# Resorting the first stage: other load queues, x normalised in halves, turned in groups of four, gate tiles as b b a a

## The diff under test

1. **Loads.** SP issues the halves of x first, then blocks 0 and 1, then the three loads of convolution weights (rows_loaded), then block 2, and then ten loads (later_loaded): the nine small ones that ACT had, and the tail of `cst`. All of these stand ahead of block 3, as does a wait for cols_turned 2. ACT issues at its start meta and the seven loads that the first stage needs (first_loaded: the identity alone out of `cst`, and six vectors into `rows`).
2. **Norms.** DVE takes meta's sum of squares, ACT those of x; DVE multiplies x in halves of 1024 columns (`normalise`).
3. **Turns.** PE runs six products of zeros (WARM) on a region that POOL clears, turns the first 57 columns of `cols`, all of meta into bank 6, and x in eight groups of four chunks (half t, quarter g), each into one of five banks. DVE takes meta with one instruction and groups 0, 1, 2, 4, 6 with one each (`take_x`); ACT takes groups 3, 5, 7 with four each. The convolution weights are turned after tile 2 (`turn_rows`) and taken at tile 3 (`take_rows`).
4. **First tile.** PE no longer waits for all of uT: quarter g of tile 0 waits for groups g and 4+g.
5. **Gate tiles** come as b0 b1 a0 a1 b2 b3 a2 a3.
6. **Beta and decay** move back by six tiles: products after tile 10, turns after 11, sums after 14; `gates` at tile 11, `gate_logits` at 12, `decays` at 15.

```diff
-            tiles += [(k, first + j, b + i, j) for j in range(4) for i, k in enumerate("ba")]
+            tiles += [(k, first + j, b + i, j) for two in ((0, 1), (2, 3)) for i, k in enumerate("ba") for j in two]
...
-N_PARAMS, N_LATER = 10, 9
+N_FIRST, N_ROWS, N_LATER = 7, 3, 10
+WARM = 6
+UT_BY_DVE, UT_BY_ACT = (0, 1, 2, 4, 6), (3, 5, 7)
...
             for b in range(len(BLOCKS)):
+                if b == 2:
+                    sp.dma_start(rows[0:96, P:2 * P], short_conv_w[0].rearrange("j (c n) -> (j c) n", n=P)
+                                 ).then_inc(rows_loaded, 16)
+                    for i in range(2):
+                        sp.dma_start(rows[0:124, P * (2 + i):P * (3 + i)], dw[124 * i:124 * (i + 1), :]).then_inc(rows_loaded, 16)
                 if b == 3:
-                    sp.wait_ge(cols_turned, 1)
+                    for dst, src in later:
+                        sp.dma_start(dst, src).then_inc(later_loaded, 16)
+                    sp.wait_ge(cols_turned, 2)
...
-            pe.wait_ge(params_loaded, 16 * N_PARAMS)
-            pe.wait_ge(x_normed, 3)
+            pe.wait_ge(warm_zeroed, 1)
+            for _ in range(WARM):
+                mm(banks[7], region_h[:, 0:P], region_h[:, P:P + BANK], start=True, stop=True)
+            pe.wait_ge(first_loaded, 16 * N_FIRST)
+            tr(banks[7][:, 0:57], rows[0:57, 0:P], ident[0:57, 0:57]).then_inc(cols_turned, 1)
+            pe.wait_ge(x_normed, 1)
             for k in range(KD):
+                last = tr(banks[6][:, META * k:META * (k + 1)], m_in[:, P * k:P * (k + 1)], ident[0:META, 0:META])
+            last.then_inc(x_turned, 1)
+            for i in range(2 * 4):
+                t, g = i // 4, i % 4
+                pe.wait_ge(x_normed, 2 + 2 * t + g // 2)
+                if i >= 5:
+                    pe.wait_ge(ut_dve, 2 + UT_BY_DVE.index(i - 5))
+                for k in range(4):
+                    last = tr(bk[1 + i % 5][:, k, :], x_in[:, t, P * (4 * g + k):P * (4 * g + k + 1)], ident)
                 last.then_inc(x_turned, 1)
-            pe.wait_ge(ut_act, KD // 2)
-            pe.wait_ge(ut_dve, KD // 2)
...
+                    if n == 0:
+                        for i in (g, 4 + g):
+                            if i in UT_BY_DVE:
+                                pe.wait_ge(ut_dve, 2 + UT_BY_DVE.index(i))
+                            else:
+                                pe.wait_ge(ut_act, 1 + UT_BY_ACT.index(i))
...
-                if n == 4:
+                if n == 2:
+                    turn_rows()
+                if n == 10:
                     gate_products()
-                if n == 5:
+                if n == 11:
                     gate_turns()
-                if n == 8:
+                if n == 14:
                     decay_sums()
```

More of the change, by code:

```diff
@@ L970, in _, with rstd_of @@
             ln_exp_table()
-            def rsqrt(out_, in_, scale, last_sem=None):
-                own.then(act_fn(lnt_of(out_), in_, ACT.Ln, bias=EPS, scale=scale))
+            def rstd_of(i, m):
+                own.then(act_fn(lnt[0:m, i:i + 1], ssq[0:m, i:i + 1], ACT.Ln, bias=EPS, scale=1.0 / D))
                 own.settle()
[L976 to L980, removed]
@@ L996, in _ @@
-            parts = ((m_in, meta_loaded, META), (x_in[:, 0, :], x_loaded0, P), (x_in[:, 1, :], x_loaded1, P))
-            for i, (v, loaded, m) in enumerate(parts):
-                act.wait_ge(loaded, 16)
-                own.then(act_fn(junk[0:m], v, ACT.Square, accum_out=ssq[0:m, i:i + 1]))
-                own.settle()
-                rsqrt(rstd[0:m, i:i + 1], ssq[0:m, i:i + 1], 1.0 / D).then_inc(rstd_ready, 1)
-            for dst, src in loads:
-                act.dma_start(dst, src).then_inc(later_loaded, 16)
@@ L1006, in _ @@
-            act.wait_ge(cols_ready, 1)
-            for k in range(1, KD, 2):
-                act.wait_ge(x_turned, k + 1)
-                act_fn(uT[:, k, :], banks[k % 4][:, 0:T], ACT.Copy, scale=g_attn[:, k:k + 1]).then_inc(ut_act, 1)
+                act_fn(rstd[0:m, i:i + 1], lnt[0:m, i:i + 1], ACT.Exp, scale=-0.5).then_inc(rstd_ready, 1)
+            rows_of = ((attn_norm, 0), (ffn_norm, 16), (delta_norm_g, 32), (conv_dw_b, 33), (conv_ln_g, 41), (conv_ln_b, 49))
+            loads = [(m_in, meta, meta_loaded), (ident, cst_in[:, 0:P], first_loaded)]
@@ new lines, in _ @@
+            loads += [(rows[r:r + a.shape[1] // P, 0:P], a[0].rearrange("(r n) -> r n", n=P), first_loaded) for a, r in rows_of]
+            assert len(loads) == 1 + N_FIRST
+            for dst, src, loaded in loads:
+                act.dma_start(dst, src).then_inc(loaded, 16)
+            act.wait_ge(x_squared, 1)
+            rstd_of(0, META)
+            act.wait_ge(x_loaded0, 16)
+            own.then(act_fn(junk, x_in[:, 0, :], ACT.Square, accum_out=ssq[:, 1:2]))
+            own.settle()
@@ new lines, in _ @@
+            rstd_of(1, P)
+            act.wait_ge(x_loaded1, 16)
+            own.then(act_fn(region_h[:, D:], x_in[:, 1, :], ACT.Square, accum_out=ssq[:, 2:3]))
+            own.settle()
+            rstd_of(2, P)
+            act.wait_ge(cols_ready, 1)
+            for i in UT_BY_ACT:
+                t, g = i // 4, i % 4
+                act.wait_ge(x_turned, 2 + i)
+                for k in range(4):
+                    last = act_fn(uT[:, 4 * g + k, META + P * t:META + P * (t + 1)], bk[1 + i % 5][:, k, :], ACT.Copy,
+                                  scale=g_attn[:, 4 * g + k:4 * g + k + 1])
+                last.then_inc(ut_act, 1)
@@ L1248, in _ @@
[L1248 to L1253 removed]
+            dve.tensor_copy(cols[:, 0:57], banks[7][:, 0:57]).then_inc(cols_ready, 1)
+            dve.wait_ge(rstd_ready, 1)
```

105 lines of the change are left out of this document (59 added, 46 removed).

## What the kernel has to compute

```
h = concat(meta, x)                      # (272, 2048)
u = rmsnorm(h, attn_norm)                # row by row, then times attn_norm
p = u @ w_in                             # 6160 columns
glu_a, glu_b, qkv, z, beta, decay = split(p)
y_conv  = conformer_conv(glu_a, glu_b)   # glu_a * sigmoid(glu_b), 31 taps, norm, silu
y_delta = gated_deltanet(silu(short_conv(qkv)), z, beta, decay)
h = h + concat(y_conv, y_delta) @ w_out
h = h + hier_moe(rmsnorm(h, ffn_norm))   # 32 experts
out = rmsnorm(h, final_norm)[16:]
```

## The kernel as it stood

| | |
|---|---|
| time, median of 3 runs | 1689.46 us (1688.36 to 1689.49) |
| the profiled execution: its own time | 1686.44 us |
| the profiled execution: its span, first to last instruction | 1684.6 us |
| PE busy | 1579.0 us, 94% of the span |
| DVE busy | 554.1 us, 33% |
| ACT busy | 239.0 us, 14% |
| mean rate of the DMA engines over the span | 284 GB/s |
| mean granted clock of PE | 0.986 |
| chain of waits, shares of the span | PE 75%, DMA 15%, DVE 5%, ACTq 2% |

### Profiler output for the unedited kernel

One profiled execution on the slowest core, in us unless ns is written; L12 is line 12 of the kernel. 1 busy time (PEld: TensorE's weight loads), 2 busy tenths in 40 slices (PEclk: granted clock), 3 DMA queues, 4 the chain that ended last, 5 costly groups with the idle time before them and its releaser, 6 DMA issues.

```text
span 1684.6 us, 18727 instructions
## 1 busy us (share of the span) xinstructions
PE 1579.0 (94%) x7657; PEld 873.2 (52%) x7657; DVE 554.1 (33%) x1121; ACT 239.0 (14%) x462; POOL 51.2 (3%) x53
## 2 busy tenths in 40 slices
PE   1899999999899999879999999999999999999995
PEld 0678877887788544524443443444344344434432
DVE  1158424433677711502132122213212221322222
ACT  2103433331111130100000000000000000000012
POOL 0000002010301000000000000000000000000000
PEclk9999999999999999889999999999999999999997
DMA  9135241220412604559999999999999999999973
GB/s 343 46 113 187 101 150 50 100 101 1 161 40 101 250 0 200 200 224 429 421 427 428 428 428 428 429 429 428 428 429 428 429 430 428 429 428 427 429 293 138
DMA packets 64224, 478.39 MB, mean 284 GB/s; under 512 B 11265, under 2 KB 11682, under 8 KB 37026
## 3 DMA queue, kind: packets, MB, share of 16 engines
q1 hardware_dynamic: 57122, 476.83, 68.7%
q10 hardware_dynamic: 7056, 0.92, 0.4%
HBM read 475.63 MB, written 2.10 MB: 284 GB/s over the span
## 4 chain that ended last, share of the span: by engine, by line
PE 75%; DMA 15%; DVE 5%; ACTq 2%; ACT 1%; issue 1%; SPq 1%; POOL 0%; DVEq 0%
PE bank L869 20%; PE bank L610 18%; DMA ring<-in_w_up_dram 14%; PE bank L900 10%; PE bank L914 7%; PE bank L737 6%; PE bank L838 4%; ACTq L1004 2%; PE bank L670 1%; PE bank L677 1%; PE bank L679 1%; PE bank L884 1%; DVE region_m L1382 1%; DVE region_m L1413 1%; DMA region_qy<-in_w_down_dram 0%
## 5 line engine op out<-in xcount | busy, mean ns | idle before, releaser
L869 PE MATMUL bank<-ring,region_m 128*64 128x512 f32 x2048 | 458.3, 598 | 10.3 <-DMA ring<-in_w_up_dram 10.3
L610 PE MATMUL bank<-region_u,ring 128*128 128x272 f32 (+1 forms) x1536 | 370.5, 394 | 0.6 <-ACT region_u L1009 0.6
L610 PEld LDWEIGHTS bank<-region_u,ring 128*128 128x128 f32 x1536 | 286.4, 192 | 53.5 <-ACT region_u L1009 1.0
L869 PEld LDWEIGHTS bank<-ring,region_m 128*64 128x64 f32 x2048 | 141.5, 137 | 289.3 <-issue 268.0
L900 PE MATMUL bank<-region_qy,region_s 128*64 128x512 f32 x1024 | 226.7, 595 | 7.1 <-DMA region_qy<-in_w_down_dram 7.1
L900 PEld LDWEIGHTS bank<-region_qy,region_s 128*64 128x64 f32 x1024 | 74.0, 138 | 153.9 <-issue 153.3
L1583 DVE TENSOR_TENSOR region_s<-region_s,bank 64x512 f32<-64x512 f32 x32 | 22.1, 692 | 347.2 <-ACT region_s L1167 347.2
L914 PE MATMUL bank<-region_m 128*128 128x512 f32 x256 | 123.2, 619 | 1.6 <-DVE region_m L1590 1.6
L838 PEld LDWEIGHTS bank<-region_m,region_u 128*128 128x128 f32 x1024 | 117.0, 194 | 14.6 <-issue 12.2
L838 PE MATMUL bank<-region_m,region_u 128*128 128x128 f32 x1024 | 120.0, 279 | 2.3 <-DVE region_m L1568 2.3
L1598 DVE TENSOR_TENSOR region_h<-region_h,bank 128x512 f32<-128x512 f32 x128 | 88.0, 687 | 79.0 <-PE bank L914 79.0
(11 more groups left out here) (245 smaller groups left out, 928.8 us busy)
## 6 DMA issues: line engine op xcount, KB each, us to landing
ring<-in_w_gate_dram SPq DMA_DIRECT2D x64, 2048.0 KB, 11.7
ring<-in_w_up_dram SPq DMA_DIRECT2D x64, 2048.0 KB, 16.1
region_qy<-in_w_down_dram SPq DMA_DIRECT2D x64, 2048.0 KB, 14.6
ring<-in_w_in_dram SPq DMA_DIRECT2D x48, 1024.0 KB, 7.3
ring<-in_w_out_dram SPq DMA_DIRECT2D x12, 1024.0 KB, 4.9
region_qy<-in_w_out_dram SPq DMA_DIRECT2D x4, 1024.0 KB, 11.8
region_qy<-in_x_dram SPq DMA_DIRECT2D x2, 1024.0 KB, 5.8
region_h<-in_x_dram SPq DMA_DIRECT2D x1, 2048.0 KB, 9.4
```

What stands on the lines that cost most here:

```text
L610: last = mm(banks[n % 2][:, 0:width], slot[s][:, 512 * k + P * j:512 * k + P * (j + 1)], uT[:, 4 * g + k, T - width:T], start=g == k == 0, ...
L869: last = mm(banks[x_][CAP * v:CAP * (v + 1), :], uTe[:, 4 * g + k, CAP * x_:CAP * (x_ + 1)], w_gu[v][:, k0:k0 + 512], start=g == k == 0, s ...
```

## Forecast, written ahead of the run

PE was taken to bound the kernel (94% busy), its one large early hole due to ACT's 34.86 us of issuing DMAs. Gain 33.1 - 0.6 = 32.5 from the median 1689.46 gave 1657.0 us, range 1647 to 1662.

## Timing with the edit

Faster: a run takes 2.4% less time than it did.

The changed kernel takes **1647.84 us** (median of 4 runs, 1646.34 to 1649.30) against 1689.30 for the kernel before, measured beside it: ratio 0.9756, 95% interval [0.9742, 0.9769]. That is 41.5 us less; 32.5 were forecast, and the time lies inside the range. The profiled execution takes 1647.11 us, its span is 1645.1; against the profile of before that is 39.3 us of its own time, 39.5 of the span.

What follows compares the result with a forecast made beforehand.

Steps and rivals of the forecast that it cites:

- the clock holds: Rival, chance 0.15: warm products carry PE through the turns at 0.11 us, tile 0 ends about 24.6; total 1649.0 us.
- ACT's queue: Start, ACT: eight loads of 0.45 us each behind a table load of 1.28, issued by about 5.6 us.
- Landing: Start: ACT's eight loads estimated to have landed at about 8.5 us, with nothing ahead on their queue.
- Warm products: Start, PE: six products as twelve matmul records take 7.1 us, ending at 8.5, while the loads land.
- Turns: Start, PE: meta's 16 turns 2.6 us, to 13.1; eight cold groups of x at 1.24 each, 9.9, to 23.0.
- Tile 0: First tile on PE: starts at 23.1, cold, takes 9.5 us, ends at 32.6 against 65.66; gain 33.1.
- turn_rows, gates, SP: After tile 0: convolution turns cost 0.6 us; DVE's wait of about 8 hidden; SP free by 72, hidden.
- Later: Rest of the kernel: the shift reaches the end; gate order in the delta rule -1 to +4 us, taken 0.
- The base: Whole kernel: gain counted from the three-run median 1689.46 us, with the profiled execution's 1686.44 lying 3.0 under it.
- The first loads hold ACT: Rival at the start, chance 0.10: one issue of 6.69 us or an equally late landing shifts everything behind `cols`; 1663.7 us.
- The hold isn't ACT's: Rival, chance 0.02: small loads are slow wherever issued because the DMA engines are; no gain, 1689 us.
- The delta rule gives some back: Rival in the delta rule, chance 0.06: four gates at 0.96 us each; total 1661 us.

Runs made afterwards that it cites:

- a: Kernel before, with only the nine small loads moved from ACT to SP, ahead of block 3: 1661.29 us, ratio 0.9828.
- c: Changed kernel with the nine small loads back on ACT, behind its squares; the tail of `cst` stays on SP: 1676.67 us, ratio 0.9926.
- d: Changed kernel without the six products of zeros (WARM = 0): 1648.91 us, ratio 0.9757.
- h: Kernel before with the nine small loads on SP and meta's turns taken out of the chunks and put first: 1652.00 us, ratio 0.9779.
- e: Changed kernel with the gate tiles in the old order b a b a and the old VectorE wait: 1648.80 us, ratio 0.9762.
- b: Kernel before with only the three loads of many pieces (w_ba, both of w_rt) moved from ACT to SP: 1662.34 us, ratio 0.9841.
- f: Changed kernel, but tile 0 waits once for all of uT instead of by quarters: 1649.72 us, ratio 0.9771.
- g: Changed kernel with x's first two groups turned ahead of the small vectors and meta, identity with its own wait: 1648.30 us, ratio 0.9763.
- j: The kernel of g run once more, unaltered, for a second profile: 1647.73 us, ratio 0.9752.
- i: Changed kernel run once more, unaltered, for a second profile: 1646.48 us, ratio 0.9748.

## Review

### Why the prediction was right, and where it was off

The sign, the place and the cause were right: the hole of ACT's queue, shown by a (29 us from that edit alone) and c (it returns). The size was 9.2 us short, 1657.0 against 1647.84, and that the time still lies inside the range, 0.8 us from its lower end, is in part luck: that end was set for another reason (*the clock holds*), and some 4 of the 9.2 us come from the last two points below and not from the first stage. By its own steps:

- **ACT's queue**: no blocked issue, as said. The issues didn't wait for the table load, as the sum had it: the first starts at 0.77, beside the load at 0.74, so the last ended at 4.65 and not at 5.6. The drain that the Trainium skill adds (ScalarE: Activation LUTs, What ACT_TABLE_LOAD costs) would have come out as 1658.3. It didn't act here, the eight issues following each other from 0.77 on, and it doesn't show elsewhere: in the kernel before a load of 1.28 us from 142.18 is followed by an activation at 143.47.
- **Landing, mis-sized**: 8.5 forecast, 11.07 measured; 6.75 us from the last issue, while the DMA engines moved x and the first slots at 358 to 380 GB/s (4 to 12 us). That these held it up is likely, but no run takes them away. The late landing moved meta's multiply to 11.56 to 12.83, where I had 10.5 for its end: 2.3 us against me.
- **Warm products**: 7.39 us against 7.1. They didn't set the path; without them tile 0 was read 0.9 or 2.3 us later than in the two profiles of the changed kernel (d), and the time was the same.
- **Turns, the step that failed**: I took 0.31 us a turn of x, from two turns in 0.62, which held part of the to and fro with meta's turns. In series they took (20.37 - 14.69)/32 = 0.18 in the changed kernel, 0.21 in h at the lower clock: 5.7 us instead of 9.9. Meta's sixteen took 1.88 instead of 2.6.
- **Tile 0, the other half of it**: forecast cold, 9.5 us, because 9 us of turns hadn't raised the clock in the kernel before. Those were mixed turns; after unmixed ones, with warm products (the changed kernel) or without (h, d), tile 0 took 7.5 to 7.6. What a stretch of work did to the clock there didn't carry over to the same work in another order.
- These terms sum to +1.6 (turns of x start at 14.69, not 13.1), -4.2 and -2.0, and the forecast left 0.1 before tile 0: it ends 4.7 us before the forecast's 32.6.
- **turn_rows, gates, SP**: turning the convolution weights took 0.46 us at 42.37, and 0.3 of the gain went between tile 0's read and the first delta turn (0.6 said); DVE's wait was 8.70 and hidden (8 said); the moved loads were issued by 52 (72 at most). All held.
- **Later, 0 said**: in the delta rule the gates came out past the low end of -1 to +4. The wait of 0.96 is gone (e has it), and behind the second pair of gate blocks the 37.5 us have become 39.2; the changed kernel's spell at 462 takes 1.6 of that back. That these cancel is chance. Then 2.5 us came at the first w_up load, 2.0 of them left at the end: 1.7 less of waiting (7.34 for 9.00) and 0.85 less in the products behind it. The wait is 8.75 to 9.00 us in the profiles of the kernel before, a, b and h, and 7.27 to 7.46 in both of the changed kernel and in c, d, e, f, g and j. So it goes with the change, though not with the nine loads (c), the warm products (d), the gate order (e) or the quarters (f); with what else, no run here tells.
- **The base**: the profile of before lay 3.0 us under its median, the profile of after 0.7 under its own; that gives 2.3 more. 4.7 + 0.3 + 2.0 + 2.3, less 0.2 between span and own time, is 9.1.

Of the rivals, *the clock holds* named the right quantity for the wrong reason: the clock was up for tile 0 not because the warm products held it (the first stretch above has 0.53, and d hasn't got them) but because it rose during the turns of x. In i and c it was up through meta's turns (1.16 us), as that rival had it, but fell in those of x (granted clock 0.78 in i and 0.80 in c from 12 to 16 us). *The first loads hold ACT* was half there, as the late landing. *The hold isn't ACT's* fell to a and c: the rule of the Trainium skill that another issuer saves only issue time (DMA: Bandwidth & Descriptors, Issuing engines are not separate DMA queues) agrees with the runs as it stands, but its "usually small" does not hold here, where the issue time was 34.86 us and in c 31.70. SP took the same loads and the tail of `cst` in 19 us (32.87 to 52.02), so it didn't jam. *The delta rule gives some back* had the sign of the gate order wrong (e); what was given back there went by the clock.

### What to carry to other kernels

An engine that both issues DMAs and computes should issue only what it needs itself before its next computing step; loads of many short pieces go to a queue behind which nothing is urgent, and in a profile the culprit of a long issue is looked for in the load ahead of it. Price an instruction in the series in which it will run: a duration read from an alternating sequence can hold the price of the alternation, and so can the clock that is read there. When a profiled gain of 1 or 2 us at one place doesn't reach the end, lay both traces side by side, the same instructions and the granted clock, stretch by stretch: in g the clock took 1.2 us in one place, and the experts took the rest in another.

### What was not expected of the hardware

- Mixed turns of 16 and of 128 rows took 0.83 us a chunk where the same three turns in unmixed series take 0.53, and PE stayed at half rate for over 13 us of them (a); unmixed, it had the full rate after 9 us (h).
- The granted clock column reads 1.00 in the first stretches of several traces while the rate is half (h's turns of x, 0.21 us apart, against 0.11 at the full rate). Rates of instructions decide there.
- DMA issues of ACT ran beside its table load (0.77 beside 0.74 to 2.02).
- None to four spells at half the clock fall in the delta rule in otherwise equal work. In all the profiles each begins right behind a wait of PE of 1.9 to 2.3 us, but not every such wait has one: the changed kernel's spell at 302 stands behind a wait of 2.17 us that ends at 301.93, and e has the same wait, to 301.99, and no spell. Each puts PE 1.2 to 1.7 us later, about as much as the runs of one kernel differ.
- The same wait for w_up, 700 us into the kernel, was 7.3 to 7.5 us in every version built on the changed kernel and 8.75 to 9.0 in every one built on the kernel before.
